# Key pairings of a recurrence as 64 by 64 products over four quadrants of TensorE

### Which function is being tuned?

```python
    def step(S, inp):
        r_t, w_t, k_t, v_t, a_t, b_t = inp
        sa = jnp.einsum('bhij,bhj->bhi', S, a_t)
        S = S * w_t[:, :, None, :] + sa[..., None] * b_t[:, :, None, :] + v_t[..., None] * k_t[:, :, None, :]
        return S, jnp.einsum('bhij,bhj->bhi', S, r_t)
```

### Which lines change?

Each product of `pairs` with 128 stationary columns becomes two with 64 columns, one for each half of the output's partitions. The order over the four quadrants of the array is (rows 0, columns 0), (rows 64, columns 64), (rows 0, columns 64), (rows 64, columns 0). The output's places in PSUM, the moving operands and the waits stay the same.

```diff
-                    for m, q in PAIRS:
-                        last = mm(ps[:, s.bank + q // HD, m * P:(m + 1) * P], s.bk[q:q + HD, m, :], s.ar[k % 2][q:q + HD, m, :],
-                                  start=True, stop=True)
+                    for m in range(NT):
+                        for r in (0, C):
+                            for q in (0, HD):
+                                w = (q + r) % P
+                                last = mm(ps[w:w + C, s.bank + q // HD, m * P:(m + 1) * P], s.bk[q:q + HD, m, w:w + C],
+                                          s.ar[k % 2][q:q + HD, m, :], start=True, stop=True)
                     last.then_inc(s.pair_done, 1)
```

### What does the profiler show before the change?

One profiled execution on the slowest core, in us unless ns is written; L12 is line 12 of the kernel. 1 busy time (PEld: TensorE's weight loads), 2 busy tenths in 40 slices (PEclk: granted clock), 3 DMA queues, 4 the chain that ended last, 5 costly groups with the idle time before them and its releaser, 6 DMA issues.

```text
span 3671.6 us, 66535 instructions
## 1 busy us (share of the span) xinstructions
PE 3509.2 (96%) x24958; PEld 3211.0 (87%) x24958; DVE 2895.3 (79%) x5791; ACT 1885.5 (51%) x3723; POOL 1121.2 (31%) x776
## 2 busy tenths in 40 slices
PE   7989999999999999999998899999999999999997
PEld 7868899899999888888897788999999997888886
DVE  6865558888888899999678656598888888999885
ACT  4332323698989433333444223147989893333333
POOL 3300341233246333333232003412233563333331
PEclk9998899999999999999999879999999999999998
DMA  3200226779899999999221002367798999999972
GB/s 124 70 2 3 67 76 230 240 266 315 293 372 403 366 368 367 363 365 347 78 81 52 2 2 78 92 237 250 275 322 290 397 391 374 363 365 367 355 283 68
DMA packets 452318, 859.20 MB, mean 234 GB/s; under 512 B 35072, under 2 KB 261152, under 8 KB 450976
## 3 DMA queue, kind: packets, MB, share of 16 engines
q1 hardware_dynamic: 309376, 430.68, 33.7%
q0 software_dynamic: 92416, 336.17, 25.3%
q10 hardware_dynamic: 50208, 88.10, 6.4%
HBM read 763.92 MB, written 90.89 MB: 233 GB/s over the span
## 4 chain that ended last, share of the span: by engine, by line
PE 80%; DVE 10%; DMA 4%; ACT 2%; issue 2%; DVEq 1%; ACTq 0%; SPq 0%; POOL 0%
PE ps L1148 29%; PE ps L1077 12%; PE ps L744 11%; PE ps L1083 6%; PE ps L750 6%; PE ps L1115 4%; DMA m<-in_u,m 3%; DVE m L2162 2%; PE ps L879 2%; PE ps L765 2%; PE ps L889 1%; PE ps L892 1%; DMA m<-in_ut 1%; DVE m L2173 1%; PE ps L854 1%
## 5 line engine op out<-in xcount | busy, mean ns | idle before, releaser
L1148 PE MATMUL ps<-m,m 128*128 128x512 f32 x4608 | 1064.0, 393 | 7.8 <-DVE m L2224 7.8
L1148 PEld LDWEIGHTS ps<-m,m 128*128 128x128 f32 x4608 | 866.4, 188 | 205.2 <-issue 8.4
L1077 PE MATMUL ps<-m,m 128*128 128x384 f32 x4096 | 756.8, 336 | 0.4 <-ACT m L1449 0.4
L1077 PEld LDWEIGHTS ps<-m,m 128*128 128x128 f32 x4096 | 715.9, 189 | 1.5 <-issue 1.5
L706 POOL DMA_INDIRECT m<-in_u,m x320 | 453.2, 1416 | 835.5 <-DVE m L2173 688.0
L1553 ACT ACTIVATE m<-m 128x1024 fp32r<-128x1024 f32 x256 | 271.2, 1060 | 626.3 <-PE ps L1148 625.4
L706 POOL DMA_INDIRECT m<-in_v,m x320 | 366.0, 1144 | 705.5 <-DVE ps L2236 549.8
L744 PE MATMUL ps<-m,m 128*128 128x272 f32 x3648 | 476.0, 292 | 28.9 <-ACT m L1220 19.4
L744 PEld LDWEIGHTS ps<-m,m 128*128 128x128 f32 x3648 | 467.6, 191 | 32.3 <-issue 25.3
L1083 PE MATMUL ps<-m,m 128*128 128x384 f32 x2048 | 416.4, 344 | 20.1 <-DVE m L2162 20.0
L672 POOL TENSOR_TENSOR m<-m,m 128x1024 fp32r<-128x1024 f32 x108 | 273.4, 2535 | 515.4 <-ACT m L1220 515.3
(11 more groups left out here) (290 smaller groups left out, 4079.1 us busy)
## 6 DMA issues: line engine op xcount, KB each, us to landing
m<-in_ut SPq DMA_DIRECT2D x512, 256.0 KB, 5.2
m<-in_v SPq DMA_DIRECT2D x256, 512.0 KB, 6.6
expert_inputs<-m ACTq DMA_DIRECT2D x256, 192.0 KB, 4.9
m<-expert_inputs SPq DMA_DIRECT2D x256, 192.0 KB, 8.0
gate_matrix<-m ACTq DMA_DIRECT2D x64, 512.0 KB, 4.1
m<-gate_matrix SPq DMA_DIRECT2D x64, 512.0 KB, 6.2
m<-in_w_in SPq DMA_DIRECT2D x44, 512.0 KB, 3.8
m<-in_wq SPq DMA_DIRECT2D x32, 512.0 KB, 3.8
```

The source lines that it names most:

```text
L1077: last = mm(ps[:, j, 0:DT], uh[j][:, k, :], x_[:, k, :], start=(k == 0 and x_ is xh), stop=False)
L1148: last = mm(ps[:, 2 * t + a, :], lhs[s][:, t * BLK:(t + 1) * BLK], rhs[s][:, a * 512:(a + 1) * 512], start=(n + w == 0), stop=(n == NK - 1 ...
```

### How long did it take before?

| | us |
|---|---|
| time, median of 3 runs | 3663.66 (3658.67 to 3666.49) |
| profiled execution, its own time | 3673.36 |
| span of the profiled execution | 3671.6 |
| PE busy | 3509.2 (96% of the span) |
| PEld busy | 3211.0 (87%) |
| DVE busy | 2895.3 (79%) |
| ACT busy | 1885.5 (51%) |

### Did it help?

Change in run time: -0.6%.

The changed kernel takes 3644.12 us (median of 5 runs, 3637.08 to 3646.52), the kernel before 3663.66 us: a ratio of 0.994 with a 95% interval of 0.9927 to 0.9952, 19.5 us less. The forecast was 3661 us, range 3646 to 3692; the time lies 1.9 us under the range. The two profiled executions lie further apart than the medians: 3673.36 us before (above all five runs beside it), 3637.08 us after (the lowest of the five).

A forecast was written before the change was run, and what follows sets the result against it. The prediction took TensorE to bound the recurrence. A gain of 0.1 us in each of 18 chunks, 2 us less, with nothing else shrinking, gave 3661 us, range 3646 to 3692.

The forecast's parts named there:

- TensorE is the bound in the recurrence: Recurrence, about 165 us of each of two layers: the chain of waits runs from one TensorE group into the next.
- the products of `pairs` (the pairings) lie on the chain of waits: Line 854, every one of 18 chunks: 16 records advance the chain by 1.16 us at full clock, 2.01 at about half.
- four quadrants run side by side: Narrow products of `pairs`: expected to run in four array quadrants in parallel, as two row or column halves already do.
- the stage gains about 0.1 us a chunk: Products of `pairs`: narrow records' faster pace, partly used up by the longer moving stream, saves 0.1 us 18 times, 2 us.
- nothing else in the chunk shrinks: Rest of each chunk: VectorE waits for the last product, so the gain is passed on, but no other part gets shorter.
- a changed clock grant: Recurrence: TensorE's granted clock, down to 0.78 in one stretch, could move the time some microseconds either way.
- The rival: Products of `pairs`: two quadrants stream at once, each chunk loses time, some 30 us, 3693 us; chance 0.35 for any slowdown over 0.2%.

### Why was the prediction wrong?

The main cause of the 19.5 us is TensorE's granted clock in the recurrence, and hardly the products that were changed. In the seven middle chunks of each layer the mean granted clock rose from 0.91 and 0.87 to 0.94 and 1.00, and these 14 chunks took 237.98 us for 252.57 in the profiled executions; the products themselves account for 1 to 3 us. This was not the luck of two executions: the mean clock over the whole run was 0.969 to 0.975 in all 37 runs of the kernel before that were taken beside the experiments, and 0.979 or 0.980 in all five of the changed kernel. Counted at half rate, the low time of the profiled executions is (1 - 0.970) x 2 x 3671.6 = 220 us before and 145 us after; half of the difference, 37 us, is about the whole difference of the two spans (3671.6 and 3635.3 us). Only some of that belongs to the change. From the start of the first chunk to that of the ninth, the two layers together took 19.6 us less; the other 16.7 us lie in code that, but for the ninth chunk's products, did not change, where the profiled execution of the kernel before was slower, by over 9 us, than that of every other kernel measured. The medians are 19.5 us apart.

Point by point:

- That TensorE is the bound in the recurrence, and that the products of `pairs` (the pairings) lie on the chain of waits in every one of the 18 chunks: held in the main. They are on the chain of the kernel before in 17 chunks and on that of the changed kernel in 16; in the third chunk of a layer the chain can run through VectorE instead.
- That four quadrants run side by side: held. Four records start together; with the order changed so that neighbours use only two quadrants, the stage took 1.59 us where it takes 1.10. The Trainium skill, "TensorE: Matmul & The Clock Gate", Part 3 (Packing small matmuls), says that several small products placed on different parts of the array run concurrently in it; the traces agree, by these two figures.
- That the stage gains about 0.1 us a chunk, 2 us in all: held in size, but it is a tenth of what was measured. The stage took 1.10 us for 1.16 at full clock, and 1.83 to 2.02 us for 2.01 or 2.08 at half clock.
- That nothing else in the chunk shrinks, and that a changed clock grant could move the time some microseconds either way: here it failed. The clock was named and mis-sized: it stood at nothing in the sum, as noise around it, and it was nearly all of the 19.5 us. Before, 11 of the 16 later chunks (all but the first of each layer) had their pairings in a spell at half clock, where the pairings took 2.01 or 2.08 us and their neighbours 1.6 to 1.8 times their time (1.12 us for 0.68, 1.04 for 0.59). After, the spells were gone in seven chunks running in the second layer; in the first, four of eight still fell, for five before, and the mean clock of the middle chunks rose only from 0.91 to 0.94.
- The rival, that only two quadrants stream at once and the kernel is slower by some 30 us: it did not come, as four did. With the products in an order in which neighbours use only two quadrants, the kernel took 3649.34 us, 5.2 us over the change and still 14.5 under the kernel before.

Why the clock rose was tested apart from the change. The kernel before, with two extra products in each chunk, in waits of 0.3 to 0.4 us, took 3642.2 us for 3664.93, at a nearly unchanged chunk (16.65 us at full clock for 16.59) and a clock of 0.99 to 1.00 in the recurrence. So the clock alone, with no stage shortened, can give as much as the change did. With the wide products simply issued twice, it took 3660.32 us for 3663.81: 16 us of added work more than paid back. The products of the state's update issued twice gave 3646.43 us for 3663.81. And with half the moving columns of the narrow products left out, so that they stream as many columns as the wide ones did, the falls came back at the chunks' borders (clock 0.91 in both layers), though that also made the chunk 0.4 us shorter at full clock. The Trainium skill, "TensorE: Matmul & The Clock Gate", Part 1 (What's actually happening), says that the slow state is the default and that activity releases it; the run with the waits filled agrees, with a mean clock of 0.982 for 0.970; the run with idle time added, told next, does not fit it as simply.

Open is why the change raises the clock. Idle time added to each chunk, in which TensorE streams nothing, also brought the time from 3664.38 to 3652.9 us (mean clock 0.977 in the profiled execution): perhaps a chunk of another length (17.14 us for 16.59) meets the clock's falls in another place, but no run tests that by itself. The change alters the length by only 0.06 us at full clock, as much as the filled waits did the other way. How much of its 19.5 us comes from the added streaming and how much from that shift was not measured.

### What carries over to other kernels?

Where a chain of small products runs on TensorE with short waits between, read the granted clock stretch by stretch and compare the same line's time at its fast and slow values before costing a change: here one line took 1.16 or 2.01 us, and that difference of 0.85 us outweighed the change's saving of about 0.1 us inside the line. A change that adds streaming for little or no time can pay through the clock, and one that removes it can bring the falls back, as the kernel with half the moving columns did. A cheap test is to fill a wait with products whose result nobody reads; in this kernel that alone was worth as much as the change. Judge by several executions of each kernel: one profiled pair here lay 36.3 us apart where the medians lay 19.5.

### What did the runs show of the hardware that was not expected?

- The clock fell in stretches in which PE was hardly idle: 121.77 us busy of 127.65 at a granted clock of 0.87, and 108.64 of 116.87 at 1.00 in the changed kernel. A high busy share in the profile did not mean a full clock: at half clock the records themselves take longer (2.01 us for 1.16 in the pairings).
- Work added to the kernel before made it faster in three kernels: by 3.5 us with the wide products issued twice, by 17.4 with the state's update issued twice, by 22.7 with two waits filled. Added idle time made it faster by 11.5 us.
- 32 records of narrow products over four quadrants (1.10 us) took no longer than 16 of wide ones (1.16 us), although twice the moving columns were streamed. In an order in which neighbours use only two quadrants they took 1.59 us.
